# The even layer's input weights loaded per column split instead of per channel chunk

### Which function is being tuned?

```python
proj = jnp.einsum('btd,de->bte', hn, w_in_even[j])            # 1024 -> 3584
a_bg, a_cg, a_x, a_z, b_val, b_gate, b_z = _split(proj, EVEN_SPLITS)   # 7 x 512
conv_a, nb_a = _causal_dwconv(buf_a[j], a_cg * a_x, conv_a_w[j])       # width 3
y_a = a_bg * conv_a * jax.nn.silu(a_z)
glu = b_val * jax.nn.sigmoid(b_gate)
conv_b, nb_b = _causal_dwconv(buf_b[j], glu, conv_b_w[j])              # width 31
conv_b = conv_b + conv_b_bias[j]
y_b = jax.nn.silu(_layernorm(conv_b, ...)) * jax.nn.silu(b_z)
out = jnp.einsum('bte,ed->btd', jnp.concatenate([y_a, y_b], axis=-1), w_out_even[j])
...
h = h + out
pe = jnp.einsum('btk,kd->btd', p[i], ple_proj[i])
h = h + pe * jax.nn.sigmoid(jnp.einsum('btd,de->bte', h, ple_gate[i]))
```

### What was edited?

The even layer's input weights become seven blocks of 1024 x 512, one for each split, instead of eight blocks that hold one chunk of 128 channels of three or four splits. A mixer takes all its blocks at once, through a new `use_group`, and keeps them for its four chunks; the projection and gate weights of `ple` are taken as a pair as well. `use_group` issues loads up to five blocks past the first of the group, where `use_block` issued up to four. The list has 25 blocks per tile; `issue_weights` with its rule for `defer` is not edited.

```diff
-        for j in range(4):
-            L.append((f"Bb{j}", v_ie[:, :, 4:7, j * 128:(j + 1) * 128], 8, (3, 128)))
-        for j in range(4):
-            L.append((f"Ba{j}", v_ie[:, :, 0:4, j * 128:(j + 1) * 128], 8, (4, 128)))
+        for nm, sp in (("Sv", 4), ("Sg", 5), ("Sz", 6), ("Sbg", 0), ("Scg", 1), ("Sx", 2), ("Saz", 3)):
+            L.append((nm, wview(w_ie, 3584)[:, :, sp * 512:(sp + 1) * 512], 8, (512,)))
...
+    def use_group(names):
+        bi0 = wst["use"]
+        issue_weights(bi0 + NSLOT)
+        out = []
+        for i, expect in enumerate(names):
+            bi = bi0 + i; si = bi % NSLOT
+            name, src, kc, fshape = allblk[bi]
+            assert name == expect, (name, expect)
+            n = int(np.prod(fshape))
+            v = ring[si][:, 0:kc * n].rearrange("p (k n) -> p k n", n=n)
+            out.append(((lambda k, c0, v=v: v[:, k, c0:c0 + 128]), ringB[si]))
+        wst["use"] += len(names)
+        return out
+
     def use_block(expect):
-        bi = wst["use"]; si = bi % NSLOT
...
-        issue_weights(bi + NSLOT - 1)
...
+        return use_group([expect])[0]
...
-    def mixerB_front(sg, j, last):
-        T = sg.T
-        lhs, wB = use_block(f"Bb{j}")
+    def mixerB_front(sg, j, last, grp):
+        T = sg.T
+        (lv, wvB), (lg_, wgB_), (lz_, wzB_) = grp
...
-            bv, bvB = proj_chunk(sg, lhs, wB, 0)
-            bg, bgB = proj_chunk(sg, lhs, wB, 128)
-            bz, bzB = proj_chunk(sg, lhs, wB, 256)
+            bv, bvB = proj_chunk(sg, lv, wvB, j * 128)
+            bg, bgB = proj_chunk(sg, lg_, wgB_, j * 128)
+            bz, bzB = proj_chunk(sg, lz_, wzB_, j * 128)
...
-            lp, wpB = use_block(f"Wp{l}{h}")
-            lg, wgB = use_block(f"Wg{l}{h}")
+            (lp, wpB), (lg, wgB) = use_group([f"Wp{l}{h}", f"Wg{l}{h}"])
...
         layer_in(sg, 0)
-        mixerB_front(sg, 0, last)
-        mixerB_front(sg, 1, last)
+        gB = use_group(["Sv", "Sg", "Sz"])
+        mixerB_front(sg, 0, last, gB)
+        mixerB_front(sg, 1, last, gB)
         mixerB_conv(sg, 0)
-        mixerB_front(sg, 2, last)
+        mixerB_front(sg, 2, last, gB)
         mixerB_conv(sg, 1)
-        mixerB_front(sg, 3, last)
+        mixerB_front(sg, 3, last, gB)
         mixerB_conv(sg, 2)
         mixerB_conv(sg, 3)
-        mixerA(sg, 0)
+        gA = use_group(["Sbg", "Scg", "Sx", "Saz"])
+        mixerA(sg, 0, gA)
```

More of the change, by code:

```diff
@@ L278, in issue_weights @@
             wst["issued"] += 1
-    def use_block(expect):
-        bi = wst["use"]; si = bi % NSLOT
-        name, src, kc, fshape = allblk[bi]
-        assert name == expect, (name, expect)
-        issue_weights(bi + NSLOT - 1)
[L285 to L288, removed]
+    def use_group(names):
[11 more added lines that the diff above has]
+        return out
+    def use_block(expect):
+        return use_group([expect])[0]
     S.dma("sp", "ld_cst", lambda e: e.dma_start(out=cst_sb[:], in_=cst), writes=(cstB,))
@@ L417, in proj_chunk, with proj_multi @@
         return bk, bkB
-    def proj_multi(sg, lhs, wB, cols, src=None, srcB=None):
+    def proj_multi(sg, specs, src=None, srcB=None):
         T = sg.T
@@ L422, in proj_multi @@
         srcB = hbfB if srcB is None else srcB
-        bks = [nbank() for _ in cols]
+        bks = [nbank() for _ in specs]
         subs = []
         for k in range(8):
-            for (bk, bkB), c0 in zip(bks, cols):
-                subs.append((lambda e, bk=bk, c0=c0, k=k: e.matmul(bk[:, 0:T], lhsT=lhs(k, c0), rhs=src[:, k, 0:T], start=(k == 0), stop=(k == 7)),
+            for (bk, bkB), (lhs, wB, c0) in zip(bks, specs):
+                subs.append((lambda e, bk=bk, c0=c0, k=k, lhs=lhs: e.matmul(bk[:, 0:T], lhsT=lhs(k, c0), rhs=src[:, k, 0:T], start=(k == 0), stop=(k == 7)),
                              (wB, srcB[k])))
@@ L438, in mixerB_front @@
         if j == 0:
-            (bv, bvB), (bg, bgB), (bz, bzB) = proj_multi(sg, lhs, wB, (0, 128, 256))
+            (bv, bvB), (bg, bgB), (bz, bzB) = proj_multi(sg, [(lv, wvB, 0), (lg_, wgB_, 0), (lz_, wzB_, 0)])
         else:
-            bv, bvB = proj_chunk(sg, lhs, wB, 0)
-            bg, bgB = proj_chunk(sg, lhs, wB, 128)
-            bz, bzB = proj_chunk(sg, lhs, wB, 256)
+            bv, bvB = proj_chunk(sg, lv, wvB, j * 128)
+            bg, bgB = proj_chunk(sg, lg_, wgB_, j * 128)
+            bz, bzB = proj_chunk(sg, lz_, wzB_, j * 128)
         th, thB = ntmp()
@@ L493, in mixerB_back_b, with mixerA @@
         S.op("dve", lambda e: e.tensor_tensor(out=ycat[:, 4 + j, 0:T], in0=s_[:, 0:T], in1=szb[:, j, 0:T], op=ALU.mult), reads=(sB, szbB[j]), writes=(ycatB[4 + j],))
-    def mixerA(sg, j):
+    def mixerA(sg, j, grp):
         T = sg.T
[L497 to L501, removed]
+        (lbg, wbgB), (lcg, wcgB), (lx, wxB), (laz, wazB) = grp
+        cg, cgB = proj_chunk(sg, lcg, wcgB, j * 128)
+        ax, axB = proj_chunk(sg, lx, wxB, j * 128)
+        bgk, bgkB = proj_chunk(sg, lbg, wbgB, j * 128)
+        az, azB = proj_chunk(sg, laz, wazB, j * 128)
         cgs, cgsB = ntmp()
@@ L572, in layer0 @@
         for j in range(1, 4):
-            mixerA(sg, j)
+            mixerA(sg, j, gA)
         if DBG == "ycat":
@@ L586, in layer1 @@
             lu, wuB = use_block(f"Bu{h}")
-            ubk = proj_multi(sg, lu, wuB, (0, 128, 256, 384)) if h == 0 else None
+            ubk = proj_multi(sg, [(lu, wuB, q_ * 128) for q_ in range(4)]) if h == 0 else None
             for q in range(4):
```

### What did one profiled run look like?

How to read it: one execution, slowest core, us unless ns; L and a number is a source line. 1 busy time by engine, 2 the same in 40 slices (tenths; PEclk the granted TensorE clock), 3 DMA queues, 4 the chain that set the end, 5 groups by cost and what they waited for, 6 DMA issues and landing times.

```text
span 1175.7 us, 14489 instructions; the slowest of 8 cores (1156.8 to 1175.7 us)
## 1 busy us (share of the span) xinstructions
PE 884.1 (75%) x4480; PEld 446.2 (38%) x4480; DVE 573.6 (49%) x897; ACT 337.5 (29%) x592; POOL 116.8 (10%) x142
## 2 busy tenths in 40 slices
PE   3559467598659979797699797976997889547662
PEld 2224123243334434243444343434443334337551
DVE  2322623575470274666613756665146575443562
ACT  2101202332332224233322342333222423313331
POOL 1183220111000000100100000000000000110005
PEclk8869768899869999899699898997998989868785
DMA  8726779999943415485331143352311423348551
GB/s 174 108 47 89 98 139 185 179 174 170 229 170 109 108 54 152 120 248 194 129 108 72 54 145 125 106 181 90 111 60 47 183 84 117 140 130 283 198 172 47
DMA packets 75189, 156.57 MB, mean 133 GB/s; under 512 B 33349, under 2 KB 52933, under 8 KB 65358
## 3 DMA queue, kind: packets, MB, share of 16 engines
q1 hardware_dynamic: 20574, 108.73, 27.3%
q0 software_dynamic: 54544, 46.93, 24.4%
HBM read 149.94 MB, written 32.57 MB: 155 GB/s over the span
## 4 chain that ended last, share of the span: by engine, by line
PE 45%; DVE 19%; DMA 18%; issue 7%; ACT 6%; POOL 4%; DVEq 0%; ACTq 0%; POOLq 0%; SPq 0%
PE bank L415 27%; PE bank L347 11%; DMA ring<-w_ie 10%; PE bank L427 6%; DVE tmp L602 5%; DMA ring<-plg 4%; DVE tmp L397 3%; POOL diag L316 2%; DMA y_p<-xio 1%; DVE ycat L609 1%; DVE lnr L478 1%; ACT L395 1%; DVE tmp L546 1%; POOL nb_s L795 1%; DVE hT L548 1%
## 5 line engine op out<-in xcount | busy, mean ns | idle before, releaser
L415 PE MATMUL bank<-hbf,ring 128*128 128x512 bf16 (+1 forms) x2120 | 429.2, 358 | 64.0 <-DMA ring<-w_ie 27.5
L415 PEld LDWEIGHTS bank<-hbf,ring 128*128 128x128 bf16 x2120 | 197.5, 101 | 280.9 <-issue 91.8
L347 PE MATMUL bank<-glu,diag 128*128 128x512 bf16 (+1 forms) x620 | 120.2, 353 | 21.0 <-POOL diag L316 21.0
L427 PE MATMUL bank<-hbf,ring 128*128 128x512 bf16 (+1 forms) x280 | 71.6, 432 | 66.6 <-DVE hbf L404 66.6
L546 DVE SCALAR_TENSOR_TENSOR tmp<-tmp,bank 128x512 f32<-128x512 f32 (+1 forms) x80 | 48.6, 608 | 85.7 <-ACT tmp L542 58.5
L347 PEld LDWEIGHTS bank<-glu,diag 128*128 128x128 bf16 x620 | 57.0, 98 | 82.2 <-issue 24.5
L461 DVE CAST xbb<-xb 128x512 bf16<-128x512 f32 (+1 forms) x20 | 17.6, 881 | 143.2 <-ACT xb L459 143.2
L415 PE MATMUL bank<-ycat,ring 128*128 128x512 bf16 (+1 forms) x320 | 69.2, 380 | 16.9 <-DVE ycat L517 16.6
L427 PEld LDWEIGHTS bank<-hbf,ring 128*128 128x128 bf16 x280 | 31.0, 121 | 106.4 <-issue 90.9
L542 ACT ACTIVATE tmp<-bank 128x512 f32<-128x512 f32 (+1 forms) x80 | 42.5, 531 | 96.5 <-PE bank L415 96.4
L397 DVE RECIPROCAL tmp<-tmp 128x512 f32<-128x512 f32 (+1 forms) x15 | 43.1, 2870 | 44.8 <-ACT tmp L395 44.8
(11 more groups left out here) (139 smaller groups left out, 922.4 us busy)
## 6 DMA issues: line engine op xcount, KB each, us to landing
ring<-wscr SPq DMA_DIRECT2D x60, 1024.0 KB, 5.0
wscr<-ring SPq DMA_DIRECT2D x16, 1024.0 KB, 8.8
ring<-wscr SPq DMA_DIRECT2D x16, 768.0 KB, 5.1
ring<-w_ie POOLq DMA_DIRECT2D x28, 256.0 KB, 5.0
ring<-w_io POOLq DMA_DIRECT2D x6, 1024.0 KB, 20.9
xio<-xp POOLq DMA_DIRECT2D x12, 512.0 KB, 6.1
ring<-wscr SPq DMA_DIRECT2D x24, 256.0 KB, 3.2
y_p<-xio POOLq DMA_DIRECT2D x12, 512.0 KB, 3.4
```

Source lines behind the costliest of these rows:

```text
L347: ins = e.matmul(out_ap, lhsT=l, rhs=r, start=(i == 0), stop=(i == n - 1))
L415: S.group("pe", [(lambda e, i=i, k=k: e.matmul(bk[:, 0:T], lhsT=lhs(k, col0), rhs=src[:, k, 0:T], start=(i == 0), stop=(i == n - 1)), (wB, ...
L427: subs.append((lambda e, bk=bk, c0=c0, k=k: e.matmul(bk[:, 0:T], lhsT=lhs(k, c0), rhs=src[:, k, 0:T], start=(k == 0), stop=(k == 7)), (wB, ...
```

### What were the times without the change?

| | |
|---|---|
| time, median of 2 runs | 1174.56 us (1172.37 to 1176.74) |
| profiled execution, its own time | 1177.49 us |
| its span on the slowest core (core 1) | 1175.7 us |
| spans of the eight cores | 1156.8 to 1175.7 us |
| PE busy | 884.1 us, 75% |
| DVE busy | 573.6 us, 49% |
| ACT busy | 337.5 us, 29% |
| GpSimd (POOL) busy | 116.8 us, 10% |
| queue q0 (issued on GpSimd), share of 16 engines | 24.4%, 46.93 MB |
| queue q1 (issued on SyncE), share of 16 engines | 27.3%, 108.73 MB |
| chain that ended last | PE 45%, DVE 19%, DMA 18%, issue 7% |

### What did the forecast say?

The prediction took weight loading as the bound where the change acts, with GpSimd waiting 107.0 us for its own serial transfers. Its terms, -50 - 15 + 25 = -40 us, gave 1135 us, range 1098 to 1165.

### Did it help?

Faster: a run takes 3.2% less time than it did.

The kernel after takes 1134.58 us (median of 11 runs) beside 1171.79 us for the kernel before (median of 10 runs). The ratio is 0.9682, with a 95% interval of 0.9657 to 0.9707. The profiled execution took 1133.51 us. This ratio and those of the experiments compare executions in the faster of the two states that the cores run in, each with executions of the kernel before taken beside them, so they are not quite the quotients of the medians.

A forecast was written before the change was run, and what follows sets the result against it.

The forecast's parts named there:

- 50 us saved by the loads in flight together: First token tile, to 165 us: 7 w_ie loads replace 28 serial ones, up to five slots in flight; 50 us saved.
- 15 us saved in the rest of the first tile: 165 to 331 us, DMA full: stores fall from 9.5 to 5.5 MB, lookahead adds little; 15 us saved.
- 25 us lost by eight more cast loads: Second tile: 52 us more DMA work fits, but four blocks of lookahead don't hide all landings; 25 us lost.
- the rival outcome of 1250 us: Twelve reloaded blocks each stall TensorE 12 us, 144 in all, against 65 saved; near 1250 us; slower given 0.09.
- Tiles three to five hardly change: The third to fifth token tiles were expected to keep nearly their times; no term in the sum.

### Why was the prediction right?

The main cause of the 37 us is that the loads of the even layer's weights no longer wait for one another inside a ring slot. In the kernel before each block came in three or four parts, each part waited until the one before had landed, and GpSimd, which issues them in order, stood still for 107.0 us in all. With only that wait taken out of the kernel before, and its short runs, block order and stores kept, the kernel took 1125.85 us (ratio 0.9589, 0.9553 to 0.9625). With the wait put back into the changed kernel, and its long runs kept, it took 1189.93 us (ratio 1.0141).

Point by point; a time in a stretch is the median over the eight cores of one execution of each kernel:

- **50 us saved by the loads in flight together, the first group of matmuls waiting for three whole blocks: right in mechanism and nearly in size.** From the first norm to the start of the first tile's output projection the kernel before takes 138.3 us and the changed one 87.6 us, 50.7 us less; counted from the start of the span, as the prediction did, it is 42.9 us, since the first norm comes later (the last point). One step was missing: the prediction counted GpSimd's waiting but not what stood behind it in the queue. TensorE waited 20.96 us for the diagonal matrices, which GpSimd reached only at 65.07 us, and 27.51 us for w_ie. In the changed kernel the matrices start at 17.32 us, and of both waits 0.29 us is left. The matmuls also ran more at the upper of the two levels of TensorE's clock (1.2 and 2.4 GHz): a mean granted clock of 0.95 in 60 to 165 us, where it was 0.79 before with TensorE idle between blocks.
- **15 us saved in the rest of the first tile by fewer stores and one block more of lookahead: right, and nearly in size.** From the output projection to the final norm it is 139.0 us before and 126.7 us after, 12.3 us less. With only the four blocks of before loaded and stored again in the second tile (the old choice of stores), the lookahead kept, the changed kernel took 140.8 us, so the moved stores account for all of it.
- **25 us lost by eight more cast loads: the term that was mis-sized.** The second tile lost 237.7 - 231.2 = 6.5 us, and the end of the first tile 30.4 - 22.4 = 8.0 us, a place that the prediction didn't name; with the old choice of stores these stretches took 231.5 and 23.5 us, so the loss comes with the eight blocks. At the end of the first tile two of the blocks stand ahead of the prompt's loads in GpSimd's queue, and TensorE waits 7.14 us. In the second tile the blocks land late, 11.4 to 18.5 us after their issue for w_ie and w_io, but the loads of the next blocks are under way while TensorE works on the present ones; its waits for the ring in that tile are 2.8 us for a gate block and 1.8 us behind a scratch load. So the rival outcome of 1250 us, with 12 us of stall for each of twelve blocks, was nowhere near.
- **"Tiles three to five hardly change": nearly.** They lose 0.2, 2.9 and 1.9 us. In the last tile, whose matmuls are a quarter as wide, TensorE waits 6.5 us for loads from the scratch tensor on the slowest core, where it was 1.4 us; 4.8 of the 6.5 stand inside mixer A's first chunk, whose last two blocks can be loaded only after mixer B's last front.
- **Left out: the start.** With five blocks in flight the prompt's own loads take 8.2 instead of 6.7 us, and the first norm starts at 42.4 instead of 34.5 us, 7.9 us lost. With the loads in series again it starts at 31.4 us.

The prediction said 1135 us and 1134.58 us were measured; its sum was -40 from 1174.56 us, and the measured difference is -37.2 from 1171.79 us. That they are so close is in part luck: two errors cancelled. The loss by cast loads was 14.5 and not 25 us, 10.5 us less, and against it stood the start and the later tiles, 12.9 us that were not in the sum. The two gains measured 63.0 of the 65 us. (Medians of stretches don't add up exactly: -63.0 + 14.5 + 12.9 is -35.6.)

The rival that the gain is the longer runs was not in the prediction, and it looked right for one run: the changed kernel with 512-byte runs took 1156.33 us. There, though, twenty issues delayed the building of the matrices into VectorE's scaling of the norm's output. With the matrices built after twelve issues it took 1141.65 us, and the first tile's stretch from its first norm to mixer B's layer norm fell from 84.1 to 71.4 us, beside 66.7 us with the long runs. On the slowest core 3.90 us of what is left are a wait of TensorE for w_ie. The Trainium skill, "DMA: Bandwidth & Descriptors", section "Why small descriptors are slow (HBM only)", gives small descriptors a fixed cost for each packet; the runs agree in direction at most, with these 4.7 us for seven blocks. The same page of the Trainium skill, section "Anatomy of one DMA — SWDGE (gpsimd) path", says that a semaphore wait of a DMA happens on the issuing sequencer; the trace agrees, with 107.0 us of GpSimd's idle time and the matrices behind it.

What stays open: the kernel before with the wait alone taken out is faster than the full change, 0.9589 against 0.9682, and the intervals don't touch. Cut into tiles, the traces put 6.1 us of that into the second one (231.6 beside 237.7 us), which the old choice of stores gives back too (231.5). There, though, the first tile pays 7.7 us, and with the wait alone taken out it doesn't (244.2). The traces show where: mixer A now holds its four blocks until its last chunk, so the first gate block is issued at 131.18 us (132.82 with the old choice of stores), where it is 121.32 us with the wait alone taken out. TensorE waits 2.35 us for the gate's blocks in the changed kernel, 6.29 + 2.54 us with the old stores in their way, and not at all there. That the grouping is the cause is argued from these waits; no run here changes the grouping alone.

### What carries over to other kernels?

When several loads fill one buffer, work out their waits once for the buffer and not once for each load: a tracker that treats two parts as two writers of the same tile puts one landing after another. On a queue that issues in order, look at what stands behind such a wait; here 27 us of set-up work that lacked nothing else made TensorE wait 21 us, beside 27.5 us for the loads themselves. And when a rule goes by a position in a list (even-numbered blocks are deferred), a new list moves work silently: here eight more blocks were read twice, +8.39 MB, for no gain, and two of them made the next tile's prompt wait in the same queue.

### What did the runs show of the hardware?

- **An elementwise instruction on GpSimd can stop one on VectorE for longer than itself.** While GpSimd built four matrices back to back (27.17 us, 6.8 us each), one scaling of 128x512 on VectorE with two inputs in SBUF took 18.9 instead of 0.74 us: eight of them started at 46.29 us and were through at 69.85 us, and the matrices ended at 64.67 us. The Trainium skill, "SBUF — State Buffer", section "Who interferes with whom", says that a VectorE instruction with two SBUF inputs contends with a GpSimd instruction that reads SBUF. The trace agrees that VectorE was stopped, and it shows more: VectorE got no turn between GpSimd's instructions. The kernel before has the same in a cast of 10.29 us (82.25 to 92.54 us) under its matrices, where other casts take 0.43 us; TensorE has no idle time there.

This line is VectorE's timeline in the kernel before:

```profile
82.25 10.29 DVE L461 CAST xbb<-xb 128x512 bf16<-128x512 f32 x1 [31.02 <-ACT xb L459]
```

- **GpSimd could not issue loads without end.** With 512-byte runs, 15 loads of 256 KB went out in 13.33 us, and then it stopped for 5.16 us and, four loads later, for 13.00 us, with no wait in the program; what held it is not shown. Five blocks of 1 MB in 2 KB runs went out in 4.59 us without a stop.
